# Two weight tails inside a group norm, a state quarter behind them, and one weight head between two output heads

**Trace summary.** One profiled execution on the slowest core, in us unless ns is written; L12 is line 12 of the kernel. 1 busy time (PEld: TensorE's weight loads), 2 busy tenths in 40 slices (PEclk: granted clock), 3 DMA queues, 4 the chain that ended last, 5 costly groups with the idle time before them and its releaser, 6 DMA issues.

```text
span 1969.5 us, 44942 instructions
## 1 busy us (share of the span) xinstructions
PE 1938.6 (98%) x18520; PEld 1904.1 (97%) x18520; DVE 1159.6 (59%) x1221; ACT 888.8 (45%) x1036; POOL 202.9 (10%) x172
## 2 busy tenths in 40 slices
PE   8999999999999999998999899999999999999999
PEld 7999999999999999998996789999999999999998
DVE  6655555555545545567698586655555555544443
ACT  5444444444444444435346445444444444444333
POOL 4000000000000000015402881000000000000000
PEclk9999999999999999999998999999999999999999
DMA  5766666666555667678972046666666666656664
GB/s 177 214 194 192 198 192 194 194 197 192 193 193 193 200 187 238 182 217 224 286 233 74 26 147 211 193 192 200 193 192 194 197 194 192 195 175 217 195 198 134
DMA packets 360671, 374.61 MB, mean 190 GB/s; under 512 B 13321, under 2 KB 353837, under 8 KB 360358
## 3 DMA queue, kind: packets, MB, share of 16 engines
q1 hardware_dynamic: 352288, 350.53, 57.5%
q0 software_dynamic: 6448, 19.71, 3.8%
q10 hardware_dynamic: 1854, 3.18, 0.5%
HBM read 368.07 MB, written 5.32 MB: 190 GB/s over the span
## 4 chain that ended last, share of the span: by engine, by line
PE 92%; DVE 4%; DMA 2%; POOL 1%; ACT 1%; issue 0%; SPq 0%; DVEq 0%; ACTq 0%; POOLq 0%
PE ps L390 29%; PE ps L392 29%; PE ps L391 29%; DMA raw<-in_w_in_dram 1%; DVE wL L365 1%; PE ps L339 1%; POOL acc L906 1%; DMA xin<-in_x_prompt_dram 0%; DVE wL L323 0%; PE ps L1996 0%; PE ps L1993 0%; PE ps L2004 0%; ACT wH L310 0%; PE ps L2020 0%; PE ps L1287 0%
## 5 line engine op out<-in xcount | busy, mean ns | idle before, releaser
L365 DVE TENSOR_TENSOR wL<-raw,wH 128x1024 fp32r<-128x1024 f32 (+1 forms) x668 | 808.5, 1216 | 727.4 <-ACT wH L310 722.9
L310 ACT ACTIVATE wH<-raw 128x1024 fp32r<-128x1024 f32 (+1 forms) x668 | 688.9, 1035 | 827.8 <-PE ps L392 770.6
L390 PE MATMUL ps<-xH,wH 128*128 128x264 f32 x3616 | 1003.6, 278 | 9.1 <-DVE wL L365 9.0
L391 PE MATMUL ps<-xL,wH 128*128 128x264 f32 x3616 | 1000.1, 277 | 0.0
L392 PE MATMUL ps<-xH,wL 128*128 128x264 f32 x3616 | 1000.0, 277 | 0.0
L390 PEld LDWEIGHTS ps<-xH,wH 128*128 128x128 f32 x3616 | 685.5, 190 | 14.1 <-issue 10.2
L391 PEld LDWEIGHTS ps<-xL,wH 128*128 128x128 f32 x3616 | 685.6, 190 | 0.2
L392 PEld LDWEIGHTS ps<-xH,wL 128*128 128x128 f32 x3616 | 685.4, 190 | 0.0
L390 PE MATMUL ps<-hH,wH 128*128 128x264 f32 x1408 | 389.2, 276 | 0.0
L391 PE MATMUL ps<-hL,wH 128*128 128x264 f32 x1408 | 388.6, 276 | 0.0
L392 PE MATMUL ps<-hH,wL 128*128 128x264 f32 x1408 | 388.6, 276 | 0.0
(11 more groups left out here) (377 smaller groups left out, 1147.6 us busy)
## 6 DMA issues: line engine op xcount, KB each, us to landing
raw<-in_ffn_w_gate_dram SPq DMA_DIRECT2D x176, 512.0 KB, 4.4
raw<-in_ffn_w_up_dram SPq DMA_DIRECT2D x176, 512.0 KB, 4.0
raw<-in_ffn_w_down_dram SPq DMA_DIRECT2D x128, 512.0 KB, 3.4
raw<-in_w_in_dram SPq DMA_DIRECT2D x100, 512.0 KB, 4.8
raw<-in_ffn_w_down_dram SPq DMA_DIRECT2D x64, 384.0 KB, 2.9
raw<-in_w_out_dram SPq DMA_DIRECT2D x32, 512.0 KB, 4.5
kb<-in_cache_swa_k_dram POOLq DMA_DIRECT2D x24, 256.0 KB, 7.1
vb<-in_cache_swa_v_dram ACTq DMA_DIRECT2D x12, 256.0 KB, 5.8
```

Of the source, the lines that this page charges most:

```text
L310: nc.scalar.activation(wH[:, k % RING, 0:nk, :], raw[:, k % RING, 0:nk, :], ACT.Copy).then_inc(S("head_made"), 1)
L365: nc.vector.tensor_tensor(wL[:, k % RING, 0:nk, :], raw[:, k % RING, 0:nk, :], wH[:, k % RING, 0:nk, :].bitcast(F32), ALU.subtract).then_i ...
L390: nc.tensor.matmul(out, wH[:, k % RING, q, cols], high, start=a, stop=False)
L391: nc.tensor.matmul(out, wH[:, k % RING, q, cols], low, start=False, stop=False)
```

**Starting point.**

- median of 3 runs: 1973.05 us (1970.86 to 1973.41)
- the profiled execution: 1971.39 us, span 1969.5 us
- TensorE busy: 1938.6 us (98%)
- VectorE busy: 1159.6 us (59%)
- ScalarE busy: 888.8 us (45%)
- GpSimd busy: 202.9 us (10%)
- VectorE waits in the group norm, before each reciprocal: 0.79 and 0.88 us
- first w_out tail behind the group norm starts: 1160.17 us
- shortest such tail: 1.21 us
- first add of a finished pair to the end of the next pair's first tail: 1183.66 to 1188.3 us

**Reference program.**

```python
y, wkv_new = wkv7_scan(wkv0, rf, decay, kmod, vf, -kk, kk * a)     # 12 heads of 64; wkv_new is an output
mu_y = mean(y); var_y = mean(square(y - mu_y))                     # per head and token
y = (y - mu_y) * rsqrt(var_y + RWKV_GN_EPS) * ln_w + ln_b
y_rwkv = (y + sum(rf * kmod * r_k) * vf) * g
...
x += concat(o_att, y_rwkv, y_conv) @ w_out                         # 264x2048 by 2048x2048
x += 0.5 * swiglu(rms_norm(x, ffn2_norm), ...)
```

**Modification.** The tails of chunks 2 and 3 move from behind RWKV's tails into the group norm, each ahead of a reciprocal. GpSimd's second quarter waits until tails 0 to 3 are made. The head of chunk 4 moves ahead of RWKV's second output head; it writes over the buffer of chunk 0's head, so it waits for chunk 0's products.

```diff
@@ act_out
-        for k in range(4, 8):
+        for k in range(5, 8):
             head_ahead(act, k)
@@ pool_rwkv, in the loop over the four quarters k
+            if k == 1:
+                pool.wait_ge(S("tail_made"), OUT + 4)
             step(g.tensor_tensor(S2[:, rows, :], *outer(smal[:, 0:C], 2), ALU.mult))
@@ act_chunks
         act_rwkv_head(act, 0)
+        head_ahead(act, 4)
         act_rwkv_head(act, 1)
@@ dve_chunks
         dve_group_centre(dve, 1)
+        tail_ahead(dve, 2)
         dve_group_scale(dve, 0)
         dve_bonus_values(dve, 1)
+        tail_ahead(dve, 3)
         dve_group_scale(dve, 1)
         dve_group_gate(dve, 0)
         dve_group_gate(dve, 1)
         dve_rwkv_tail(dve, 0)
         dve_rwkv_tail(dve, 1)
-        tail_ahead(dve, 2)
-        tail_ahead(dve, 3)
```

**Effect.** New time over old: 1.0025, so close to no change.

The changed kernel takes 1976.19 us (median of 12 runs, 1973.76 to 1978.83) against 1971.61 us (12 runs, 1969.04 to 1974.56): 4.6 us slower. The ratio is 1.0025, that is 0.25%, with a 95% interval of 1.0017 to 1.0033. The profiled executions differ by 5.6 us of span (1975.1 against 1969.5).

A forecast was written before the change was run, and what follows sets the result against it. TensorE was taken to bound the kernel. The 4.3 us saved were given back as a wait of about 5 us at chunk 11, late by 0.4, plus 1.9 at chunk 12: +2.3 us, 1975.3 us, range 1970.8 to 1979.0.

The forecast's parts named there:

- What the moves save: TensorE between 1162 and 1173 us: 2.6 us idle and about 1.7 us of clock go; chunk 8 starts near 1176.8.
- GpSimd's lateness: State quarters: second starts 8.9 us later, at about 1151.5; last store lands at 1187.4, chunk 11 ready at 1189.7.
- What it costs behind 1175 us: TensorE at chunks 11 and 12: the 4.3 us given back, late by 0.4, then 1.9 more; +2.3 us in sum.
- Chunk 11: TensorE waits about 5 us, until 1189.7 instead of coming at 1189.3 as before: late by 0.4 us.
- Chunk 12: Its tail follows the finished pair's add, squares and head, 4.6 us against 2.7 of chunk 11's products: 1.9 in the sum.
- the old wait: TensorE before the change, 1162 to 1173 us, waiting for tails of chunks 2 to 5; clock 0.66, about 1.7 us.
- the prediction's slower case: Both late quarters run fully beside tails and the clock falls again behind the wait: 1978.5 us; chance of slower 0.25.
- the likeliest case: Whole kernel at 1975.3 us, +2.3 us, within 0.2% of before; chance of same 0.62.

**Why the prediction held, and where its sum was short.**

The main cause of the result: GpSimd's second state quarter was made to wait for the moved tails, which put the second and third 8.5 us back and the start of the fourth 11.4 us. The changed kernel took 1976.19 us against 1971.61. With that wait alone taken out it took 1968.61 us, 3.0 us faster than before; the kernel before with nothing but nearly the same delay (8.40 us of waiting, 8.70 in the changed kernel) took 1976.12 us, 4.5 us slower.

**What the moves save: right.** The prediction took 4.3 us of idle time and clock between 1162 and 1173 us as saved. TensorE ran through that stretch at full clock and came to chunk 8 at 1178.86 - 2.74 = 1176.1 us, forecast 1176.8; before, chunk 8 had begun at 1180.88. With half of GpSimd's later work left out, so that nothing of it stood in the way, the kernel was 4.1 us faster than before, though the shorter work itself may have a part in that.

**GpSimd's lateness: right, in part by luck.** The last store was forecast to land at 1187.4 us; ScalarE's head of chunk 11, which waits for it, started at 1187.91. The forecast added 11.0 and 15.3 us for the third and fourth quarter, though its own text gives 11.5 and 15.8, which would make 1188.4. They took 12.6 and 14.6 us, and the second quarter started 0.4 us earlier than forecast: the errors nearly cancel. When chunk 11 got buffers that need no store, the time fell to 1970.48 us, the same as before (ratio 0.9998, 0.9989 to 1.0007). So the late release of one buffer is worth the whole net loss, about 0.27%.

**What it costs behind 1175 us: too small.** The prediction had one wait of about 5 us at chunk 11, which gives back the 4.3 us and 0.4 more, and 1.9 us at chunk 12: 2.3 us slower in all. In the profiled executions chunk 11 began 1.30 us later than before (1190.28 against 1188.98), chunk 12 3.77 and chunk 13 5.54 us later, and behind that nothing was added: the spans differ by 5.6 us. So the sum was short in three places:

- Chunk 11, by 0.9 us. Its tail ended at 1190.23 us, forecast 1189.7. And the prediction counted chunk 11's start before from 1181.16, a product inside chunk 8, which had begun at 1180.88.
- Chunk 12, by 0.6 us.
- The clock behind chunk 12's wait, 1.8 us, the largest of the three. From 1196.3 to 1199.6 us TensorE was granted 0.50, the lower of its two levels (1.2 instead of 2.4 GHz), as in the kernel before behind a wait of 2.12 us. The sum counted the clock that the old wait had cost (0.66 over 5 us) and none for the new waits.

The clock behind a new wait stood only in the prediction's slower case, 1978.5 us or 5.4 us above before, which is nearer to the measured 4.6 than the likeliest case.

The lost time can also be added up without the path: three waits, 2.74 us before chunk 8, 1.39 before chunk 11 and 2.20 before chunk 12, are 6.3 us, and the two stretches of low clock cost another 3.3 us. Less the 4.3 us saved that is 5.3. But only the second stretch is time that the forecast missed. The first, behind the wait before chunk 8, ended well before chunk 11, whose start the last store set; without it TensorE would have waited that much longer at chunk 11. This follows from the times of the rows and was not tried by itself.

**The wait before chunk 8: not foreseen as such.** It comes from GpSimd's work beside VectorE's tails. Before the change the two tails of the activations and the four weight tails behind them took 0.90 and 5.06 us there, with GpSimd done; after it, beside quarter four, the first two took 3.08 us and three weight tails 9.52. In the kernel before with only the delay put in, the slow tails, with the clock behind the waits that they caused, were the whole loss: six of them took 19.02 us instead of 15.35, TensorE waited 2.20 us before chunk 8, and not at all for chunk 11.

Who pays depends on who is first. In the changed kernel with the wait taken out, two single tails in the norm kept their 1.21 us and GpSimd's operations, which began 0.04 and 0.06 us behind them, took about 1 us more each. In an unbroken row beside GpSimd a tail took 3.17 us, some 2 us more than alone, about the length of one of GpSimd's operations (1.9 to 2.4 us). The Trainium skill, page "SBUF — State Buffer", section "Who interferes with whom", says that a VectorE instruction with two SBUF inputs contends with a GpSimd instruction that reads SBUF, under an exclusive lock, and that the order of issue decides who waits. The lengths in both cases agree with that. The new wait protected little: with it taken out, the tails in the norm came first in the profiled execution, if only by 0.04 and 0.06 us, and all 11 runs (1965.79 to 1970.53 us) were faster than the median before. Whether the tails always come first no run shows. With the wait, the quarters were moved to where VectorE makes tails without a pause.

The direction, a small loss, and the range (1970.8 to 1979.0) were right. The size was not: 2.3 us slower was forecast as the likeliest case, 4.6 measured, twice as much.

**What to carry to other kernels.**

Before an engine off the critical path is told to wait, follow its last product to whoever needs its buffer and compare the delay with the slack there: here 8.5 us of delay, and a further 2.0 us in slower quarters, met 9.0 us of slack (the last store had landed at 1177.7, chunk 11 started at 1189.0, and its head and tail take 2.3). Look also at what the delayed work will then run beside. And put the clock into the price of new waits of TensorE, along the path: 6.3 us of idle time carried 3.3 us of clock here, but only the half behind the last wait came on top of the forecast, since a later wait swallowed the other.

**What the runs showed of the hardware.**

A tail that began just ahead of a GpSimd operation lost nothing (1.21 us) while the GpSimd operation went from 1.90 to 2.93 us and from 2.37 to 3.38; in a row of six the tails took 3.17 us each. The price of the same overlap falls on one engine or on both.

Waits of TensorE of nearly the same length differed in what followed. Behind 2.12 us in the kernel before, the clock was 0.66 over the next 5 us; behind 2.20 us in the kernel before with GpSimd delayed, it stayed at 1.00. The wait of 2.12 us had another of 0.44 us shortly before it, the one of 2.20 us had none near it. But a single wait of 2.74 us, in the changed kernel with buffers of its own for chunk 11, was followed by the lower level (0.50 from 1178.0 to 1181.4). What decides this stays open.
